# When GpSimd's adaptive-norm sums begin, and where TensorE and VectorE take their groups

### What is the reference?

```python
def first_block(x, ...):
    for i in range(2):
        f1 = swiglu(rmsnorm(h, g[0]), w_gate[i, 0], w_up[i, 0], w_down[i, 0])
        h = h + 0.5 * rmsnorm(f1, g[1])
        m = mixer_i(rmsnorm(h, g[2]))     # 0: neighbourhood, 1: differential attention
        h = h + rmsnorm(m, g[3])
        f2 = swiglu(rmsnorm(h, g[4]), w_gate[i, 1], w_up[i, 1], w_down[i, 1])
        h = h + 0.5 * rmsnorm(f2, g[5])
    return h[:, 16:]
...
def third_block(x, c, w_ada, b_ada, ...):
    cond = silu(c)                        # 1024
    mod = cond @ w_ada + b_ada            # w_ada: 1024 x 6144
    sh1, sc1, g1, sh2, sc2, g2 = split(mod, 6)
    h = rms_norm_3(x, norm1_g) * (1.0 + sc1) + sh1
    ...
```

### Which lines change?

GpSimd waits for one more semaphore value before its first load: the second evacuated tile of `gu01` (the gate and up product of the first layer's second MLP). TensorE and VectorE no longer take a group within the joints; they take one behind block 0 and one behind block 1 of `gu10`, `qkv1`, `gu11` and `in2`. The number of groups and their order stay.

```diff
@@ gate_up (TensorE)
                     if b0 + b == 0:
                         pe_norm(pe, x.width)
-                        if ada:
-                            pe_ada(pe)
+                    if ada and b0 + b < 2:
+                        pe_ada(pe)
@@ scale_first (VectorE)
             if b == 0:
                 dve_scale(v, width)
-                if ada:
-                    dve_ada(v)
+            if ada and b < 2:
+                dve_ada(v)
             tasks(b, i, nb)
@@ GpSimd's program
         pool.wait_ge(mod_in, 1)
         pool.wait_ge(pair_logits, NA_PAIRS)
+        pool.wait_ge(evac_done, L["gu01"].e0 + 2)
         pool.sem_inc(ada_cols, 2)
```

### Where does the old version spend its time?

How to read it: one execution, slowest core, us unless ns; L and a number is a source line. 1 busy time by engine, 2 the same in 40 slices (tenths; PEclk the granted TensorE clock), 3 DMA queues, 4 the chain that set the end, 5 groups by cost and what they waited for, 6 DMA issues and landing times.

```text
span 2476.9 us, 37237 instructions
## 1 busy us (share of the span) xinstructions
PE 2158.9 (87%) x13494; PEld 1797.7 (73%) x13494; DVE 1543.3 (62%) x2782; ACT 949.2 (38%) x1700; POOL 765.7 (31%) x740
## 2 busy tenths in 40 slices
PE   7999997999899898799996999897976778777878
PEld 6998977999899896699995999886952333232323
DVE  4555648654865677676467564545676767676664
ACT  4444354444344435334445453444431212211111
POOL 0000018000820280280000000001167777777774
PEclk9999999999899999899997999986988888999999
DMA  5555525555465462355532456531499999999997
GB/s 181 174 170 180 196 93 172 196 174 174 153 208 172 147 205 85 111 179 189 173 130 86 147 183 197 169 118 56 138 361 409 409 409 409 409 410 409 409 409 310
DMA packets 154327, 551.77 MB, mean 223 GB/s; under 512 B 17488, under 2 KB 19920, under 8 KB 153184
## 3 DMA queue, kind: packets, MB, share of 16 engines
q0 software_dynamic: 80640, 293.64, 30.4%
q1 hardware_dynamic: 70512, 244.87, 30.2%
q10 hardware_dynamic: 3056, 11.72, 1.3%
HBM read 549.11 MB, written 1.05 MB: 222 GB/s over the span
## 4 chain that ended last, share of the span: by engine, by line
PE 69%; DMA 12%; DVE 10%; POOL 4%; issue 3%; ACT 2%; DVEq 0%; ACTq 0%; POOLq 0%
PE psum L442 18%; PE psum L444 18%; PE psum L443 18%; PE psum L1990 8%; DMA freed<-in_peer_v,idxs 4%; DMA space<-in_peer_u,idxs 4%; PE psum L507 3%; DMA dab<-in_peer_u,idxs 2%; DVE xl L1502 2%; POOL freed L2629 1%; DMA vt<-in_peer_v,idxs 1%; DVE sq L2307 1%; DVE h L1515 1%; POOL space L2614 1%; DVE wl L399 1%
## 5 line engine op out<-in xcount | busy, mean ns | idle before, releaser
L399 DVE TENSOR_TENSOR wl<-raw,wh 128x1024 fp32r<-128x1024 f32 (+1 forms) x475 | 606.6, 1282 | 542.5 <-ACT wh L393 540.2
L442 PE MATMUL psum<-xh,wh 128*128 128x272 f32 (+1 forms) x2760 | 819.3, 297 | 114.1 <-DVE xl L1502 80.3
L444 PE MATMUL psum<-xh,wl 128*128 128x272 f32 (+1 forms) x2760 | 809.6, 293 | 0.0
L443 PE MATMUL psum<-xl,wh 128*128 128x272 f32 (+1 forms) x2760 | 807.8, 293 | 0.0
L393 ACT ACTIVATE wh<-raw 128x1024 fp32r<-128x1024 f32 (+1 forms) x475 | 487.1, 1035 | 421.6 <-PE psum L444 411.3
L442 PEld LDWEIGHTS psum<-xh,wh 128*128 128x128 f32 x2760 | 538.5, 195 | 126.6 <-issue 89.2
L443 PEld LDWEIGHTS psum<-xl,wh 128*128 128x128 f32 x2760 | 539.4, 195 | 0.2
L444 PEld LDWEIGHTS psum<-xh,wl 128*128 128x128 f32 x2760 | 539.1, 195 | 0.0
L1990 PE MATMUL psum<-freed,space 128*128 128x512 f32 x564 | 274.4, 634 | 84.7 <-ACT space L1825 57.5
L1990 PEld LDWEIGHTS psum<-freed,space 128*128 128x128 f32 x564 | 109.2, 202 | 247.2 <-issue 181.0
L443 PE MATMUL psum<-hidl,wh 128*128 128x272 f32 (+1 forms) x960 | 275.7, 287 | 0.0
(11 more groups left out here) (331 smaller groups left out, 2445.2 us busy)
## 6 DMA issues: line engine op xcount, KB each, us to landing
raw<-in_gu SPq DMA_DIRECT2D x176, 512.0 KB, 4.3
raw<-in_dn SPq DMA_DIRECT2D x96, 512.0 KB, 4.2
space<-in_ada POOLq DMA_DIRECT2D x48, 512.0 KB, 4.8
raw<-in_up SPq DMA_DIRECT2D x32, 512.0 KB, 3.9
raw<-in_in SPq DMA_DIRECT2D x30, 512.0 KB, 3.7
raw<-in_dn SPq DMA_DIRECT2D x32, 384.0 KB, 3.1
raw<-in_na_qkv SPq DMA_DIRECT2D x24, 512.0 KB, 3.8
raw<-in_da_qkv SPq DMA_DIRECT2D x24, 512.0 KB, 4.4
```

The lines of the kernel that those rows point to most:

```text
L399: v.tensor_tensor(wl[:, n % SLOTS, 0:width], raw[:, n % SLOTS, 0:width], wh[:, n % SLOTS, 0:width].bitcast(F32), ALU.subtract).then_inc(sp ...
L442: pe.matmul(dst, wh[:, s, w_], xh_, start=first, stop=False)
L443: pe.matmul(dst, wh[:, s, w_], xl_, start=False, stop=False)
L444: mm = pe.matmul(dst, wl[:, s, w_], xh_, start=False, stop=last)
```

### How long did it take before?

| | before |
|---|---|
| median of 3 runs | 2468.63 us (2466.28 to 2477.26) |
| the profiled execution's own time | 2478.62 us |
| its span | 2476.9 us |
| TensorE matmul, busy | 2158.9 us (87%) |
| VectorE, busy | 1543.3 us (62%) |
| ScalarE, busy | 949.2 us (38%) |
| GpSimd, busy | 765.7 us (31%) |
| chain that ended last | PE 69%, DMA 12%, DVE 10%, POOL 4% |

### What was predicted before the run?

TensorE was taken to set the pace inside the layers, VectorE's chain of eight chunks in the joints. 45 - 5 - 10 - 1, about 29 us off 2468.6 us, gave 2439 us, range 2426 to 2453 us.

### Did it help?

New time over old: 0.9916, so faster.

The changed kernel took 2455.68 us (median of 7 runs, 2448.77 to 2458.28), against 2468.40 us before (median of 7, 2466.28 to 2479.65). The ratio is 0.9916, with a 95% interval of 0.9898 to 0.9934: faster by 0.84%, which is 20.7 us of 2468.4 (16 to 25 us). The two medians as they stand are only 12.7 us apart (0.9948), and how the ratio weighs the single runs is not on record. The times of both kernels fall into two clusters: before, five of the seven lie at 2466 to 2469 us and two at 2477 to 2480; after, one lies at 2448.8 us and six at 2454 to 2459. Lower cluster against lower the gain is 19 us, upper against upper about 23 us, so the two medians come from different clusters.

What follows compares the result with a forecast made beforehand.

Steps and rivals of the forecast that it cites:

- The main cause of the gain: In the four joints ahead of gu01, gu10, qkv1 and gu11: GpSimd no longer keeps VectorE waiting, 4 x 11.3 = 45 us gained.
- the price of GpSimd's run in `gu01`: In gu01, where nearly a whole run of GpSimd beside the products is new: 4 us lost.
- its strongest way to fail: Beside the products: VectorE falls behind with wl for whole runs, TensorE loses what the joints gain; about 2474 us with groups' price.
- The moved groups: Four groups leave a joint for the busy stream behind block 1: 1.23 us each, about 5 us lost.
- The extra loss in the three later layers: In the three layers whose sums start later: 2 us more lost in each.
- The 1 us for VectorE's evacuation of block 1: Behind block 1: VectorE's evacuation of that block also waits for the group, 1 us lost.

Runs made afterwards that it cites:

- the two kernels with small sums: The kernel before and the changed kernel, each with GpSimd's multiplications and additions cut to 8 of 256 columns: 2415.31 and 2427.21 us, single executions.

### Why was the prediction right in its direction and mechanism, and short in one price?

The prediction was 2439 us (2426 to 2453), a gain of 29 us. The ratio gives a gain of 20.7 us (16 to 25 us); applied to the 2468.6 us from which the prediction started, that is 2447.9 us, inside the range; the median of the runs themselves, 2455.68 us, lies 3 us above it.

A joint, in what follows, is the stretch between two layers, from the root of the sums of squares to the end of the sums behind the next layer's first block; VectorE works through eight chunks there, and TensorE waits for them. A group is three blocks of GpSimd's product, which TensorE turns into columns. The later joints are those ahead of `gu10`, `qkv1` and `gu11`.

**The main cause of the gain** is that GpSimd's additions and multiplications left the joints, where VectorE's chain of chunks alone sets the pace. The four joints took 25.5, 28.6, 28.7 and 28.7 us and take 17.0, 17.6, 17.0 and 17.0 us: 43.0 us gained, where the prediction had 45. It had taken 11.3 us for each; the first gave 8.6 and the others 11.0 to 11.7. That it is the arithmetic was shown by cutting it to 8 of 256 columns in the kernel before ("small sums" below): with loads and groups still in the joints, they fell to 17.0 to 17.6 us. That the moved groups bring it, and not the later start, was shown by doing one part alone. The groups alone took 2455.99 us, 0.9927 of before; the later start alone took 2478.80 us, 1.0011 of before (0.9994 to 1.0027).

**Which operations are held up.** In `gu01` after the change, from 445 to 460 us, `hidl<-sil,hidh` and `wl<-raw,wh`, which read two operands in SBUF, stretch: two of the former take 2.43 us, where with small sums one takes 0.435 us (median). `sil<-psum,pr`, of the same size and with one operand in PSUM, stays at 0.78 us for two. GpSimd's operation on 512 columns takes 2.05 us there, and 1.26 us in the joint of the kernel before. One pair shows how: `wl` starts at 444.95 us, GpSimd's multiplication that started at 444.65 ends at 446.56, and `wl` ends 1.1 us behind it (447.65), near the 1.23 us that it takes undisturbed. The Trainium skill, in "SBUF — State Buffer", section "SBUF: two separate sides", says that VectorE and GpSimd share a pair of ports as an exclusive lock, held for a whole instruction, and that VectorE needs it for operations with two SBUF inputs when GpSimd's operation reads SBUF. By that rule the other engine waits the instruction out and isn't merely slowed; the trace agrees, with the operations that stretch (2.43 us for two), those that don't (0.78 us for two), and the pair just told.

**The step that failed is the price of GpSimd's run in `gu01`.** The prediction put it at 4 us; the stretch from root to root less its joint grew from 197.4 to 208.8 us, 11.4 us, and with GpSimd's arithmetic cut it lost nothing. So the later start, which by the prediction's terms gives 11.3 - 4 = 7 us, gave none. The 4 us were sized from one window of `gu10` in the kernel before (681 to 743 us), in which 14.7 us of GpSimd's work went with 30 matmuls, 3.8 us, lost. That window holds only the last 17 us of a GpSimd run of 81 us, and about half of the 30 matmuls are missing from 691 to 701 us, where TensorE was busy 9.8 of 10 us at a granted clock of 0.83; what lowered it there was not tried. A whole run of 87 us was thus priced like the end of one.

Nor is the loss in proportion to GpSimd's work. While the sums run, VectorE and ScalarE need 14.6 us to split the weights of two blocks, and TensorE needs 11.9 us to use them. At first TensorE lives on the units split ahead and loses nothing; then it loses about 2.7 us in every such turn until the run ends. In `gu01` this reserve lasted about 25 us of the 87, in `gu10` after the change about 50 us of a run of similar length. Why it lasts longer there was not tried; in the first 40 us `wl` took 1.73 us in the mean in `gu10`, and in `gu01`, in the 40 us from 428.5 us on, 1.98 us. That VectorE falls behind with `wl` for whole runs is what the prediction had named as its strongest way to fail; it came true, but for a part of each run, and took back only a part of what the joints gained.

**The other terms.** The moved groups were priced at 1.23 us each; between the two kernels with small sums the three ahead of `in2` cost 3.65 us, near the 3.7 us of that price. The extra loss in the three later layers was put at 6 us, beside these groups. Without their joints the three stretches grew by 3.2, 5.6 and 2.4 us, 11.2 us in all, so about 7.5 us were lost beside the groups. The largest of them, 5.6 us, lies from `qkv1` to `o1`: GpSimd's run now reaches past `qkv1` into the attention. From the attention's first product of queries and keys to the next root the kernel takes 91.9 us where it took 87.6, and with small sums 87.3; GpSimd is busy 18.7 of the 23 us from 920 us on, where in the like 23 us before (from 938 us) it had no work. The 1 us for VectorE's evacuation of block 1 was not measured by itself. Ahead of the first joint 1.6 us were gained that the prediction had not counted.

In sum, up to the root ahead of `in2`: 43.0 + 1.6 - 11.4 - 11.2 = 22.0 us. Behind it one more group moves, for about 1.2 us.

### What carries over to other kernels?

Work on GpSimd that reads SBUF isn't free beside VectorE, even where VectorE is busy only 62% of the span; put it where VectorE isn't what the path waits for, and take its hand-over signals out of the joints that release it. When such work moves under a stream bounded by TensorE, price it by the time that VectorE takes for a turn beside it, its waits for ScalarE included (14.6 us here, with 11.6 us busy), against TensorE's time for the same weights (11.9 us), and by how long the reserve of units split ahead lasts. A window that holds the end of such a run doesn't give the price of a whole one. Before adding a delay to a start, ask what the work will collide with at its new place: here the delay alone gained 7.9 us in one joint and lost 11.5 us behind it.

### What did the runs show of the hardware that was not expected?

VectorE and GpSimd fell into step: in `gu01` after the change VectorE's turn, in which it splits the weights of two blocks, settled at 14.6 us, just two of GpSimd's half blocks of 7.3 us.

In the six traces the product `in3` with the window attention takes one of two lengths, 102.7 to 102.8 us at a granted clock of 0.87, or 109.8 to 109.9 us at 0.80. Both came with the groups in the joints and with the groups moved, so a difference of 7 us between two single profiles can be this alone.
